# Order of the short items in two split products, and where a small projection is scaled

## What was changed

The items of three and two row tiles of the down products stand in another order in a column block: down_a [3,3,3,3,3,3,2,2] becomes [3,2,3,3,2,3,3,3], down_b [3,3,3,3,3,2,2,2] becomes [3,2,3,2,3,2,3,3]. In the small projection the columns of `gl` come first, so that the unscaled product can be multiplied with `c_gate_w2` straight from `cols1`; the norm's factor and both biases are applied by VectorE behind that, and the second turn, its copy and the scaled rows go. The gate bias is loaded broadcast to 128 partitions. The steps stay on their slots, but what each step holds is moved.

```diff
@@ -50,20 +50,14 @@
 FULL = [(0, [0, 1]), (1, [0, 1])]
 
 
-def split_counts(total, items):
-
-    return [total // items + (i < total % items) for i in range(items)]
-
-
-
 def gemm_specs():
     four = [4] * 4
     return [
         ("ckv_k", 1, four, CH), ("ckv_v", 1, four, CH), ("win", 12, four, CH), ("wout_ac", 4, [4] * 3, CH),
         ("wout_b", 4, [4], CH), ("cq", 1, four, CH),
         ("co", 4, [4], CH),
-        ("up_a", 11, four, CH), ("down_a", 4, split_counts(22, 8), CH),
-        ("up_b", 10, four, CH), ("up_t", 1, four, CH // 2), ("down_b", 4, split_counts(21, 8), CH),
+        ("up_a", 11, four, CH), ("down_a", 4, [3, 2, 3, 3, 2, 3, 3, 3], CH),
+        ("up_b", 10, four, CH), ("up_t", 1, four, CH // 2), ("down_b", 4, [3, 2, 3, 2, 3, 2, 3, 3], CH),
         ("win2", 5, four, CH), ("cmp_k", 1, [8] * 4, CHID), ("cmp_v", 1, [8] * 4, CHID),
         ("z", 2, four, CH), ("win2g", 6, four, CH),
         ("merge", 8, four, CH), ("pa", 4, [4] * 2, CH), ("pb", 4, [4] * 2, CH), ("wo", 4, four, CH),
@@ -1076,11 +1070,9 @@
         tsum = toe_place((A_H, N_H), 2 * TOE + 16, (TOE, TOE))
 
         w_s1 = tt1f[:, 2048:2432]
-        srow = tt1f[:, 2432:2480]
         cols1 = tt1f[0:24, 2480:2736]
-        glt = tt1f[0:C_R, 2480:2736]
         w_g2 = tt1f[0:C_R, 2736:3120]
-        gb = tt1f[0:1, 3120:3504]
+        gb = tt1f[:, 3120:3504]
         fb = tt1f[:, 3504:3512]
         LAW = 16 + 2 * C_KW
         la = tt1f[:, 3512:3512 + LAW]
@@ -1096,7 +1088,7 @@
                 load(e, "toe_tables", tadd[i], t_in[f"toe_add{i}"])
             load(e, "small1", w_s1, t_in["w_small1"])
             load(e, "small1", w_g2, t_in["c_gate_w2"])
-            load(e, "small1", gb, t_in["c_gate_b"])
+            load(e, "small1", gb, t_in["c_gate_b"].to_broadcast([P, C_KW]))
             load(e, "small1", fb, t_in["f_bias"].to_broadcast([P, B_H]))
             load(e, "small1", tri[:], t_in["tri"])
             load(e, "gla", lmask, t_in["lmask"][:, 0:SMALL_L, :])
@@ -1229,10 +1221,9 @@
             for t in range(TT):
                 e.wait_ge(evac[t], g.c + n + 1)
 
-        s1_mm, s1_row, s1_tr, s1_gl, s1_la, s1_abs, s1_ln, s1_log, s1_cum, s1_split, s1_cols, s1_colc = [
-            sem(n) for n in ("small_prod", "small_rows", "gl_turned", "gl_copied", "gate_logits", "gate_abs",
-                             "gate_ln", "log_gates", "gates_summed", "small1_split", "small1_columns",
-                             "small1_copied")]
+        s1_la, s1_abs, s1_ln, s1_log, s1_cum, s1_split, s1_cols, s1_colc = [
+            sem(n) for n in ("gate_logits", "gate_abs", "gate_ln", "log_gates", "gates_summed", "small1_split",
+                             "small1_columns", "small1_copied")]
         s2_split = sem("small2_split")
         QUARTERS = 4
 
@@ -1255,23 +1246,15 @@
                     mm.then_inc(s1_cols, 1)
                 yield
             e.wait_ge(s1_colc, 1)
-            for t in range(TT):
-                mm = pe_.matmul(wk[4][:, S + t * 24:S + (t + 1) * 24], cols1[:, t * P:(t + 1) * P], ident[0:24, 0:24],
-                                start=True, stop=True, is_transpose=True)
-            mm.then_inc(s1_mm, 1)
-            yield
-            e.wait_ge(s1_row, 1)
-            for t in range(TT):
-                mm = pe_.matmul(wk[5][0:C_R, t * P:(t + 1) * P], srow[:, t * 24 + 8:t * 24 + 24], ident[:],
-                                start=True, stop=True, is_transpose=True)
-            mm.then_inc(s1_tr, 1)
-            yield
-            e.wait_ge(s1_gl, 1)
             got(e, "small1", 5)
             for t in range(TT):
-                pe_.matmul(wk[t][:, 0:C_KW], glt[:, t * P:(t + 1) * P], w_g2, start=True, stop=False)
-                mm = pe_.matmul(wk[t][:, 0:C_KW], ones[0:1, :], gb, start=False, stop=True)
+                pe_.matmul(wk[4][:, S + t * 24:S + (t + 1) * 24], cols1[:, t * P:(t + 1) * P], ident[0:24, 0:24],
+                           start=True, stop=True, is_transpose=True)
+            for t in range(TT):
+                mm = pe_.matmul(wk[t][:, 0:C_KW], cols1[0:C_R, t * P:(t + 1) * P], w_g2, start=True, stop=True)
             mm.then_inc(s1_la, 1)
+            yield
+            yield
             yield
             yield
             e.wait_ge(s1_log, 1)
@@ -1299,20 +1282,12 @@
             e.wait_ge(s1_cols, 1)
             act_.activation(cols1, wk[4][0:24, 0:S], ACT.Copy).then_inc(s1_colc, 1)
             yield
-            e.wait_ge(s1_mm, 1)
-            e.wait_ge(scaled, mix.norm.ready)
-            for t in range(TT):
-                ins = act_.activation(srow[:, t * 24:(t + 1) * 24], wk[4][:, S + t * 24:S + (t + 1) * 24], ACT.Copy,
-                                      scale=mix.norm.inv(t))
-            ins.then_inc(s1_row, 1)
-            yield
-            e.wait_ge(s1_tr, 1)
-            act_.activation(glt, wk[5][0:C_R, 0:S], ACT.Copy).then_inc(s1_gl, 1)
             yield
             e.wait_ge(s1_abs, 1)
             act_.activation(la_t, la_t, ACT.Exp)
             e.drain()
             act_.activation(la_t, la_t, ACT.Ln, bias=ones[:, 0:1]).then_inc(s1_ln, 1)
+            yield
             yield
             yield
             e.wait_ge(s1_cum, 1)
@@ -1328,24 +1303,26 @@
             dve_.tensor_tensor(ws1_lo[:], w_s1, ws1_hi[:].bitcast(F32), ALU.subtract).then_inc(s1_split, 1)
             for _ in range(2 + QUARTERS):
                 yield
-            e.wait_ge(s1_row, 1)
             got(e, "small1", 5)
-            for t in range(TT):
-                dve_.tensor_tensor(la[:, t * 8:t * 8 + 8], srow[:, t * 24:t * 24 + 8], fb, ALU.add)
-            yield
-            yield
             e.wait_ge(s1_la, 1)
             for t in range(TT):
-                dve_.tensor_copy(la[:, 16 + t * C_KW:16 + (t + 1) * C_KW], wk[t][:, 0:C_KW])
+                inv = mix.norm.inv(t)
+                dve_.scalar_tensor_tensor(out=la[:, t * 8:t * 8 + 8],
+                                          in0=wk[4][:, S + t * 24 + C_R:S + (t + 1) * 24], scalar=inv, in1=fb,
+                                          op0=ALU.mult, op1=ALU.add)
+                dve_.scalar_tensor_tensor(out=la[:, 16 + t * C_KW:16 + (t + 1) * C_KW], in0=wk[t][:, 0:C_KW],
+                                          scalar=inv, in1=gb, op0=ALU.mult, op1=ALU.add)
             e.drain()
             dve_.scalar_tensor_tensor(out=la_t, in0=la, scalar=-1.0, in1=la, op0=ALU.mult,
                                       op1=ALU.min).then_inc(s1_abs, 1)
             e.drain()
-            yield
             dve_.tensor_scalar(la, la, 0.0, None, ALU.min)
+            yield
+            yield
             e.drain()
             e.wait_ge(s1_ln, 1)
             dve_.tensor_tensor(la, la, la_t, ALU.subtract).then_inc(s1_log, 1)
+            yield
             yield
             yield
         small1 = Steps("small1", small1_pe, small1_act, small1_dve, 7 + QUARTERS)
@@ -3087,7 +3064,7 @@
     qa, ka, va, qb, kb, vb, fl, qc, kc, vc, rc, gl = o[:12].tolist()
     weights("win", cols(w, [(qc, 384), (kc, 384), (vc, 768), (rc, 768), (qa, 768), (ka, 768), (va, 768), (qb, 512),
                             (kb, 512), (vb, 512)]))
-    a["w_small1"] = cols(w, [(fl, 8), (gl, 16)]).reshape(KD, P, 24).transpose(1, 0, 2).reshape(P, KD * 24).copy()
+    a["w_small1"] = cols(w, [(gl, 16), (fl, 8)]).reshape(KD, P, 24).transpose(1, 0, 2).reshape(P, KD * 24).copy()
     wo = i["w_out"][0]
     weights("wout_ac", np.concatenate([wo[A_W + B_W:], wo[0:A_W]]))
     weights("wout_b", wo[A_W:A_W + B_W])
```

More of the change, by code:

```diff
@@ L1343, in small1_dve @@
             e.drain()
+            dve_.tensor_scalar(la, la, 0.0, None, ALU.min)
             yield
-            dve_.tensor_scalar(la, la, 0.0, None, ALU.min)
+            yield
             e.drain()
```

## The program it belongs to

```python
def rms_norm(x, g):
    xf = x.astype(jnp.float32)
    y = xf * lax.rsqrt(jnp.mean(xf * xf, axis=-1, keepdims=True) + EPS)
    return (y * g.astype(jnp.float32)).astype(x.dtype)

def hybrid_mixer(h, w_in, f_bias, rel_table, c_gate_w2, c_gate_b, c_norm, w_out):   # h = rms_norm(x, norm_mix)
    proj = h @ w_in
    qa, ka, va, qb, kb, vb, fl, qc, kc, vc, rc, gl = jnp.split(
        proj, np.cumsum(PROJ_SPLITS)[:-1].tolist(), axis=-1)      # fl: 8 columns, gl: 16 columns
    ...
    o_b = forgetting_attention(heads(qb, B_HEADS), heads(kb, B_HEADS), heads(vb, B_HEADS), fl + f_bias)
    log_alpha = jax.nn.log_sigmoid((gl @ c_gate_w2 + c_gate_b).astype(jnp.float32)) / C_GATE_TAU
    o_c = gla_chunked(heads(qc, C_HEADS), heads(kc, C_HEADS), heads(vc, C_HEADS), heads(log_alpha, C_HEADS))
    ...

def conv_ffn(h, w_up, conv_w, conv_b, w_down):        # w_down: 5504 x 2048, 43 tiles of 128 rows
    ...
    return (jax.nn.silu(g) * val) @ w_down
```

## Where the time went without the edit

| | |
|---|---|
| time, median of 3 runs (lowest to highest) | 2924.46 us (2921.62 to 2924.98) |
| profiled execution: its own time, its span | 2922.52 us, 2920.6 us |
| TensorE matmuls busy | 2845.4 us, 97% |
| TensorE weight loads busy | 2353.9 us, 81% |
| VectorE, ScalarE busy | 1628.7 us (56%), 1394.6 us (48%) |
| granted TensorE clock, mean | 0.995 |
| chain that ended last, by engine | PE 92%, DVE 3%, ACT 2%, issue 1%, DVEq 1%, DMA 1% |

### Profiler output for the unedited kernel

One profiled execution on the slowest core, in us unless ns is written; L12 is line 12 of the kernel. 1 busy time (PEld: TensorE's weight loads), 2 busy tenths in 40 slices (PEclk: granted clock), 3 DMA queues, 4 the chain that ended last, 5 costly groups with the idle time before them and its releaser, 6 DMA issues.

```text
span 2920.6 us, 36442 instructions
## 1 busy us (share of the span) xinstructions
PE 2845.4 (97%) x13669; PEld 2353.9 (81%) x13669; DVE 1628.7 (56%) x2165; ACT 1394.6 (48%) x2016; POOL 54.1 (2%) x97
## 2 busy tenths in 40 slices
PE   7999999999999999999999989999999999999998
PEld 6787778888887888878788878888888888888886
DVE  4565656465554555555566676465655444444454
ACT  4454545566543444454554465343444443344433
POOL 1001000000000000000000000000000000000000
PEclk9999999999999999999999999999999999999999
DMA  7445434455545555455574434336555555555553
GB/s 262 146 161 196 162 130 173 148 200 182 179 167 191 201 187 187 152 180 196 180 265 154 148 130 173 116 116 227 184 186 178 185 200 197 190 187 187 187 188 129
DMA packets 78599, 518.87 MB, mean 178 GB/s; under 512 B 9608, under 2 KB 9824, under 8 KB 24208
## 3 DMA queue, kind: packets, MB, share of 16 engines
q1 hardware_dynamic: 71616, 487.73, 47.9%
q0 software_dynamic: 6864, 29.51, 2.9%
HBM read 508.78 MB, written 12.35 MB: 178 GB/s over the span
## 4 chain that ended last, share of the span: by engine, by line
PE 92%; DVE 3%; ACT 2%; issue 1%; DVEq 1%; DMA 1%; ACTq 0%; SPq 0%
PE acc L315 28%; PE acc L317 27%; PE acc L316 27%; DVE w_lo L217 1%; PE wk L831 1%; PE wk L1950 1%; PE wk L862 1%; PE wk L2641 1%; PE wk L2632 1%; ACT w_hi L211 1%; PE wk L682 1%; PE wk L563 1%; PE wk L2639 1%; PE wk L845 0%; DMA x<-in_x 0%
## 5 line engine op out<-in xcount | busy, mean ns | idle before, releaser
L217 DVE TENSOR_TENSOR w_lo<-w_raw,w_hi 128x1024 fp32r<-128x1024 f32 x968 | 1093.3, 1171 | 925.3 <-ACT w_hi L211 924.2
L211 ACT ACTIVATE w_hi<-w_raw 128x1024 fp32r<-128x1024 f32 x968 | 932.6, 1011 | 1062.2 <-PE acc L317 1049.3
L315 PE MATMUL acc<-w_hi,h_hi 128*128 128x512 f32 (+1 forms) x2336 | 925.4, 396 | 12.4 <-ACT x L2788 4.8
L317 PE MATMUL acc<-w_hi,h_lo 128*128 128x512 f32 (+1 forms) x2336 | 909.1, 389 | 0.0
L316 PE MATMUL acc<-w_lo,h_hi 128*128 128x512 f32 (+1 forms) x2336 | 908.7, 389 | 0.0
L315 PEld LDWEIGHTS acc<-w_hi,h_hi 128*128 128x128 f32 x2336 | 440.4, 189 | 112.5 <-issue 15.0
L317 PEld LDWEIGHTS acc<-w_hi,h_lo 128*128 128x128 f32 x2336 | 439.9, 188 | 92.1
L316 PEld LDWEIGHTS acc<-w_lo,h_hi 128*128 128x128 f32 x2336 | 440.5, 189 | 86.1
L315 PE MATMUL acc<-w_hi,f_hi 128*128 128x512 f32 x856 | 334.9, 391 | 7.3 <-DVE x L373 6.1
L317 PE MATMUL acc<-w_hi,f_lo 128*128 128x512 f32 x856 | 333.2, 389 | 0.0
L316 PE MATMUL acc<-w_lo,f_hi 128*128 128x512 f32 x856 | 333.1, 389 | 0.0
(11 more groups left out here) (421 smaller groups left out, 2268.0 us busy)
## 6 DMA issues: line engine op xcount, KB each, us to landing
w_raw<-in_w_up_a SPq DMA_DIRECT2D x76, 1024.0 KB, 4.8
w_raw<-in_w_up_b SPq DMA_DIRECT2D x72, 1024.0 KB, 4.8
w_raw<-in_w_win SPq DMA_DIRECT2D x68, 1024.0 KB, 4.8
w_raw<-in_w_merge SPq DMA_DIRECT2D x32, 1024.0 KB, 4.8
w_raw<-in_w_down_a SPq DMA_DIRECT2D x32, 1024.0 KB, 4.8
w_raw<-in_w_down_b SPq DMA_DIRECT2D x32, 1024.0 KB, 4.8
w_raw<-in_w_win2g SPq DMA_DIRECT2D x24, 1024.0 KB, 4.8
w_raw<-in_w_down_a SPq DMA_DIRECT2D x24, 768.0 KB, 4.2
```

The costliest lines, as they stand in the source:

```text
L211: act_.activation(w_hi[:, s % SPL, a:b], w_raw[:, s % RAW, a:b], ACT.Copy).then_inc(hi_ready, 1)
L217: dve_.tensor_tensor(w_lo[:, s % SPL, a:b], w_raw[:, s % RAW, a:b], w_hi[:, s % SPL, a:b].bitcast(F32), ALU.subtract).then_inc(lo_ready, 1)
L315: pe_.matmul(o, xh, wh, start=kt == 0, stop=False)
L317: mm = pe_.matmul(o, xl, wh, start=False, stop=kt == K - 1)
```

## A guess before measuring

The prediction took TensorE to bound the kernel. About -6.5 us from the down products and -4 us from the small projection sum to -10.5 us from 2924.5; it predicted 2914.5 us, range 2910 to 2921.

## On the chip

The kernel now needs 0.53% less time.

| | before | after |
|---|---|---|
| median | 2924.2 us of 5 runs (2920.66 to 2924.98) | 2908.17 us of 5 runs (2904.74 to 2908.4) |
| ratio after / before | | 0.9947, 95% interval 0.9933 to 0.996 |
| profiled execution, span | 2920.6 us | 2902.9 us |

The experiments ran on two chips. On that of four of them (order alone, projection alone, wait put back, last item long) the kernel before took 2921.41 us in the median of 14 runs (2916.86 to 2925.51), on that of the other two (gate matmuls put back, last item short) 2922.63 us in one run.

A forecast was written before the change was run, and what follows sets the result against it.

The forecast's parts named there:

- A three-tile last item covers the add that frees the accumulators: Ends of down-product column blocks: 6 more matmuls give 1.37 us of cover, removing at least 8.8 of 9.3 us waits.
- A short item behind down_a's first costs a wait: down_a, item 2's split behind an epilogue: TensorE gets there 1.37 us earlier and will wait 1.3 us.
- The waits for the add, taken at their listed length, are worth 8.8 us: Down products, eight waits at column block ends: of 9.3 us listed, at least 8.8 us go.
- The other short items cost 1 us: Down products: one 2.73 us item must hide 2.4 us of conversion; 1 us allowed for all, down_b's first included.
- The small projection gives 4 us: Small projection: 1.7 us from bias matmul pairs and turns, plus the 2.4 us log-gate wait; net about -4 us.
- The forecast of faster: Whole kernel: faster by over 0.2% with chance 0.78, within 0.2% 0.19, slower 0.03.
- The strongest way to a slower kernel: Down products: twenty short items each expose 0.7 us of conversion, 14 us against 13, about 2926 us; chance of slower 0.03.

## Afterwards

### Why the sum of the prediction was too small

The change made the kernel 16 us faster, by two separate causes. With the item order changed alone the stage of the down products became 8.0 us shorter, because TensorE no longer waits at the end of a column block for VectorE's add; with the small projection changed alone its stage became 6.0 us shorter, because matmuls, a wait and a stretch of half clock are gone. Together that is 14 us; 10.5 us had been predicted. What the prediction lacked is mainly 1.7 us of TensorE's clock and 1.3 us by which the waits for the add cost more than their listed length. (An item is a piece of the weights, two or three row tiles long, which ScalarE and VectorE convert into a high and a low part before TensorE multiplies it; a column block has eight items.)

**A three-tile last item covers the add that frees the accumulators: right.** The prediction took 8.8 us off 9.3 us of waits; they fell to 0.5 us. What it mis-sized is what such a wait costs: see below. With only the last item made short again the waits were back at 9.0 us and the stage 9.9 us longer, and with the short items side by side but the last one long they stayed at 0.4 us. So it is the last item's length, not the spreading.

**A short item behind down_a's first costs a wait: right, 1.3 us predicted, 1.4 us measured.** An epilogue keeps ScalarE and VectorE busy there, and the item behind the short one comes late; by the starts of the matmuls 1.35 us more were lost there than before. With a long item in that place and the short ones side by side this wait is gone, and the stage was 2.1 us shorter still.

**The waits for the add, taken at their listed length, are worth 8.8 us: too small, they were worth 10.1.** This is the mis-sized term of the down products. A listed wait begins at the end of the last matmul's record, which is 0.16 us longer than the step to the next matmul, and the first step behind the wait takes about 0.1 us more than the others. By the starts of the matmuls the eight ends of column blocks cost 11.3 us before and 1.2 us after.

**The other short items cost 1 us: too much.** The prediction set one two-tile item of 2.73 us against 2.4 us of conversion and allowed 1 us for the thin margin. Only the one behind down_b's first item, beside another epilogue, shows a loss, 0.4 us against 0.1 us before. So the item order brought 10.1 - 1.35 - 0.3 = 8.4 us by this count; the stage fell by 8.2 us, and -6.5 us had been predicted.

**The small projection gives 4 us: wrong, it gave 6.0.** This is the failed step. The parts that were counted, 1.7 us of matmuls and 2.4 us of wait, were right (the gate matmuls take 1.4 us in the chain instead of 2.8, and no wait for the log gates is left), but TensorE's clock was left out: the prediction priced the matmuls and the wait only by their own length. In the kernel before, the granted clock was halved for 3.4 us from 87 us on, so the 16 sum matmuls of 96 x 256 took 5.2 us in the chain against 3.5 us at full clock. In the kernel after there is no half clock there. That it hangs on what was removed is shown from both sides, by one run each. With a wait of 2.9 us put back, the clock was halved for 6.8 us and the stage took 6.2 us more. With the four gate matmuls of 16 and one rows put back and no wait, it was halved for 3.4 us right behind them and the stage took 4.6 us more, 2.8 of it theirs. The four traces with the new projection and nothing of the old put back have no half clock in that stage; the four with the old one, or with its wait or its matmuls put back, have it. So the removal was worth 4.1 us of work and wait plus about 1.7 us of clock. The Trainium skill, in "TensorE: Matmul & The Clock Gate", Part 1, says that the array runs either at 1.2 or at 2.4 GHz, by how busy it has been of late. The wait that was put back agrees, with the granted clock at half for 6.8 us; the matmuls that were put back show the lower level for 3.4 us although TensorE's row has no idle time.

**What stays open: about 3.5 us between the two profiled executions.** The stage up to the first small product was 2.5 us shorter and the stretch from the projection to down_a 1.0 us. The second goes with a stretch of half clock near 425 us, which lasted 6.8 us before and 3.4 us after, and 3.4 or about 6.8 us in all between 388 and 432 us in the other traces, with no relation to the change. For the first, the input that the first turns wait for landed 1.2 us earlier, and the first large matmuls stepped at 0.43 us until about 18.4 us after, but until about 22.4 us before, against 0.23 us later (the granted clock reads 1.00 there in both). The traces with the old projection had the first small product at 38.8 and 38.2 us, those with the new one at 36.3 to 38.3 us. These overlap, so chance is enough to explain it, but a small effect is not excluded. The same page of the Trainium skill, in the same part, says that the number of slow matmuls at a kernel's start changes from run to run; the slow steps of the traces, until 22.4 us in the one and 18.4 us in the other, agree.

The two stages that the experiments explain give 14.2 us, inside the measured interval (12 to 20 us). Taken off the 2924.2 us of before they give 2910.0 us, the lower end of the predicted range; the last 1.8 us below it have no cause that a run shows. Nor do whole times add up better: on their chip the order alone brought 11.8 us and the projection alone 7.4 us by the medians, 19.2 us together.

**The forecast of faster: right.** The strongest way to a slower kernel was 0.7 us of exposed conversion at each of twenty short items; a new wait, of 1.4 us, was seen at one of them, and 0.3 us more at another.

### What to carry to other kernels

Where items of unequal length make up a block, end the block with a long one, because the hand-over of the accumulators hides behind it, and keep the short ones away from steps that load the converting engines: with the last item long and the first items long too, the stage was 10.3 us shorter than before (one run), against 8.2 us for the order of this change. Count a wait of TensorE from the start of one matmul to the start of the next, not by its listed length. Price a wait, or matmuls with few rows, not by their own length alone: read the granted clock just behind them, and add what the half clock costs the work that follows. Compare stages of two traces, since whole executions differ by some us from clock stretches elsewhere.

### What the runs showed of the hardware

A stop of TensorE cost 0.25 us more than the wait listed for it: in the stages of the down products 1.17 us for 0.90, 1.81 for 1.58, 1.63 for 1.36.

TensorE's clock fell to its lower level with the engine continuously busy: right behind four float32 matmuls of 16 and one rows, 2.8 us long, in two of three traces that had them. The granted clock read 0.5 from 71.4 and 71.3 us on, at their end or up to 0.5 us behind it, for 3.4 us, with no idle time of TensorE near. In the third trace it fell behind a wait of 2.4 us that came later, and that same wait brought nothing in the trace of the old projection in which the clock had been halved behind the matmuls. A wait of 2.9 us brought 6.8 us of half clock, 3.3 us of time, in one trace. With the old projection the stage's length was the same, 52.6 and 52.7 us, whichever of the two had brought the half clock.
